# The last two experts of a 32-expert layer: rows brought to the tokens by one-hot products on chip

**Profile.** The page is one execution under the profiler, slowest core; times in us unless marked ns, Lnnn a source line. Parts: engine busy times, 40 slices in busy tenths (PEclk is TensorE's granted clock), DMA queues, the critical chain, the costliest instruction groups (busy, mean ns, idle before and its releaser), DMA issues.

```text
span 714.6 us, 11520 instructions
## 1 busy us (share of the span) xinstructions
PE 606.4 (85%) x4502; PEld 381.0 (53%) x4502; DVE 308.7 (43%) x777; ACT 183.0 (26%) x478; POOL 138.2 (19%) x175
## 2 busy tenths in 40 slices
PE   4869997999688899999998999599999787878740
PEld 2446654664456676656665879575555343334310
DVE  1321310112594564577463226665544433433228
ACT  1301000000484454534343114321211111111122
POOL 3030400022202232324420000212222212212110
PEclk9979999999889999999999998699999999999975
DMA  9999666896613669999997946789999999999944
GB/s 305 409 373 372 186 256 264 311 394 237 242 67 122 238 243 402 401 423 401 414 403 300 422 181 240 251 298 417 417 416 417 415 418 417 417 414 418 400 162 151
DMA packets 48747, 232.86 MB, mean 326 GB/s; under 512 B 6572, under 2 KB 6748, under 8 KB 32188
## 3 DMA queue, kind: packets, MB, share of 16 engines
q1 hardware_dynamic: 31242, 148.42, 52.4%
q0 software_dynamic: 14624, 77.41, 28.2%
q10 hardware_dynamic: 2834, 6.39, 2.5%
HBM read 221.35 MB, written 16.59 MB: 333 GB/s over the span
## 4 chain that ended last, share of the span: by engine, by line
PE 51%; DMA 21%; SPq 14%; DVE 6%; ACT 2%; issue 2%; ACTq 1%; POOL 1%; DVEq 0%; POOLq 0%
PE ps L1729 9%; DMA ring<-cache_moba_k,v_row 9%; PE ps L2032 8%; PE ps L1841 5%; PE ps L1937 5%; SPq L505 5%; SPq L504 5%; DMA ring<-w_in 4%; PE ps L1738 4%; PE ps L2041 3%; DMA ring<-w 3%; SPq L509 3%; DMA ring<-w_ada 3%; PE ps L1626 2%; PE ps L1861 2%
## 5 line engine op out<-in xcount | busy, mean ns | idle before, releaser
L2032 PE MATMUL ps<-ring,work 128*64 128x256 f32 x704 | 85.2, 398 | 17.0 <-DMA ring<-w 17.0
L2032 PEld LDWEIGHTS ps<-ring,work 128*64 128x64 f32 x704 | 52.2, 143 | 55.9 <-issue 21.0
L1729 PE MATMUL ps<-xh,ring 128*128 128x320 f32 x256 | 73.4, 446 | 6.8 <-DMA ring<-w_in 6.8
L1841 PE MATMUL ps<-cst,ring 128*128 128x128 f32 x512 | 61.0, 279 | 7.7 <-DMA ring<-cache_moba_k,v_row 3.7
L1513 DVE TENSOR_SCALAR work<-work 128x128 f32<-128x128 f32 x32 | 14.8, 462 | 117.7 <-ACT work L962 117.7
L1729 PEld LDWEIGHTS ps<-xh,ring 128*128 128x128 f32 x256 | 49.5, 196 | 29.1 <-DMA ring<-w_in 7.1
L1841 PEld LDWEIGHTS ps<-cst,ring 128*128 128x128 f32 x512 | 57.3, 143 | 13.0 <-DMA ring<-cache_moba_k,v_row 5.0
L1273 DVE COPY work<-ps 128x512 f32<-128x512 f32 x64 | 44.2, 692 | 21.9 <-PE ps L1841 21.9
L687 POOL DMA_INDIRECT scr_y<-work,y_row x32 | 31.3, 978 | 111.3 <-DVE work L1524 94.8
L861 ACT COPY work<-ps 128x512 f32<-128x512 f32 x64 | 37.2, 589 | 35.1 <-PE ps L1841 35.1
L2041 PE MATMUL ps<-ring,work 128*64 128x512 f32 x176 | 42.4, 604 | 0.0
(11 more groups left out here) (398 smaller groups left out, 893.8 us busy)
## 6 DMA issues: line engine op xcount, KB each, us to landing
ring<-w SPq DMA_DIRECT2D x66, 1024.0 KB, 22.5
ring<-w_ada SPq DMA_DIRECT2D x4, 4096.0 KB, 13.9
work<-w SPq DMA_DIRECT2D x15, 1024.0 KB, 22.9
xh<-w SPq DMA_DIRECT2D x10, 1024.0 KB, 22.5
ring<-w_ada SPq DMA_DIRECT2D x4, 2048.0 KB, 13.6
ring<-w_in SPq DMA_DIRECT2D x2, 4096.0 KB, 34.5
ring<-w_in SPq DMA_DIRECT2D x2, 2048.0 KB, 28.4
ring<-w_out SPq DMA_DIRECT2D x1, 4096.0 KB, 17.4
```

The lines of the kernel that those rows point to most:

```text
L1729: last = mm(ps[r % 4][:, 0:NT], wv[:, k, col:col + P], hT[:, k, :], start=(k == 0), stop=(k == KC - 1))
L1841: last = tp(ps[4 + k % 4][:, t * P:(t + 1) * P], kd[:, q, t, c * P:(c + 1) * P], ident)
L2032: last = mm(o, h_cur[:, par, c, :], w[:, c, f], start=(c == 0), stop=(c == KC - 1))
```

**Old kernel.**

| what | value |
|---|---|
| times of three runs | 711.53, 712.35, 715.75 us |
| the profiled execution (its span) | 714.6 us |
| mean granted TensorE clock | 0.937 of full speed |
| TensorE (PE) busy | 606.4 us, 85% |
| VectorE (DVE) busy | 308.7 us, 43% |
| DMA traffic | 232.86 MB, mean 326 GB/s |

**Computes.**

```python
# 320 tokens, each with two experts and two weights: 640 assignments
order = jnp.argsort(flat_e)                      # assignments sorted by expert
y = (silu(rows @ w1[e]) * (rows @ w3[e])) @ w2[e]   # per expert, D -> 256 -> D
contrib = y[dest] * flat_w[order][:, None]
moe = zeros((N, D)).at[tok_sorted].add(contrib)  # each token sums its two rows
x = x + gate * moe
out = rmsnorm(x, g_final)
```

**Change tried.** Only the rows of experts 0 to 29 (`SENT` = 30) go through `scr_y`; GpSimd writes zeros there for the rows of experts 30 and 31, early in the expert loop. Two one-hot matrices over rows and tokens, with the assignment weights in them, are formed by VectorE while the sorted rows are turned, are turned by TensorE between the first two experts and copied to SBUF by ScalarE (`from_late`). At the end TensorE multiplies them with the rows of experts 30 and 31, which stay in SBUF. For tiles 0 and 1 TensorE also adds the two loaded rows, through diagonal matrices of their weights. The order of the last experts on TensorE changes: out(29) stands ahead of turn(30) and hidden(31). `y_a` and `y_b3` move to the fourth expert slot. Some semaphores are renamed or merged.

```diff
-        y_a = region(0, 3 * D).rearrange("p (t d) -> p t d", t=3)
-        y_b3 = [region(3072, D), region(4096, D), region(17408, D)]
+        y_a = eslot[3][:, 0:3 * D].rearrange("p (t d) -> p t d", t=3)
+        y_b3 = [eslot[3][:, (3 + t) * D:(4 + t) * D] for t in range(3)]
...
+        FIN_BANKS = ((4, 5), (7, 0), (1, 2))
+        SENT = NE - 2
...
-            sp.wait_ge(S["pool_set"], 3)
+            sp.wait_ge(S["zero_dma"], 16 * 3)
             for par in range(2):
-                sp.wait_ge(S[f"y_dma{par}"], 16 * NE // 2)
+                sp.wait_ge(S[f"y_dma{par}"], 16 * SENT // 2)
...
+                if e == 6:
+                    pool.wait_ge(S["idx_mm"], 3)
+                    nc.gpsimd.memset(y_last, 0.0).then_inc(S["pool_set"], 1)
+                    pool.wait_ge(S["pool_set"], 3)
+                    for late in range(SENT, NE):
+                        pool.indirect_dma_start(y_halves, bass.IndirectOffsetOnAxis(y_row[:, late:late + 1], 0), y_last,
+                                                None, bounds_check=2 * ASSIGN - 1, oob_is_err=False
+                                                ).then_inc(S["zero_dma"], 16)
-            for e in range(NE - 4, NE):
+            for e in range(NE - 4, SENT):
                 store_block(e)
...
+            act.wait_ge(S["idx_mm"], 3)
+            for i in range(2):
+                nc.scalar.copy(from_late[i], ps[2 + i][:, 0:NT]).then_inc(S["r_a"], 1)
...
+            def late_matrix(i):
+                tt(to_late[i], at_rank[:, 0:3, :], of_late[:, 0:3, i:i + 1].broadcast_to([P, 3, BLK]), ALU.mult)
+                link(tt(late_part, at_rank[:, 3:6, :], of_late[:, 3:6, i:i + 1].broadcast_to([P, 3, BLK]), ALU.mult))
+                return tt(to_late[i], to_late[i], late_part, ALU.add)
             for j in range(NJ):
+                if j == 1:
+                    link(tt(of_late, A.rearrange("p a t n -> p (a t) n")[:, :, SENT:NE],
+                            wt.rearrange("p a t -> p (a t)").unsqueeze(2).broadcast_to([P, 6, 2]), ALU.mult))
+                    link(late_matrix(0))
...
+            late_matrix(1).then_inc(S["slot"], 1)
...
                 v.wait_ge(y_in[t], 32)
-                link(stt(a, b, tex[0:n, t:t + 1], a, ALU.mult, ALU.add))
-                link(stt(a, a, wt[0:n, 0, t:t + 1], g_of[t][0:n, :], ALU.mult, ALU.mult))
+                if i == 0:
+                    link(stt(a, b, tex[0:n, t:t + 1], a, ALU.mult, ALU.add))
+                v.wait_ge(S["fin_mm"], i + 1)
+                for hf in range(2):
+                    half = slice(512 * hf, 512 * hf + 512)
+                    rows = ps[FIN_BANKS[i][hf]][0:n, :]
+                    if i == 0:
+                        last = stt(a[:, half], a[:, half], wt[0:n, 0, t:t + 1], rows, ALU.mult, ALU.add)
+                    else:
+                        last = tt(a[:, half], rows, g_of[t][0:n, half], ALU.mult)
+                link(last)
+                if i == 0:
+                    link(tt(a, a, g_of[t][0:n, :], ALU.mult))
                 tt(x, x, a, ALU.add).then_inc(S["fin_x"], 1)
...
+            pe.wait_ge(S["slot"], 3)
+            pe.wait_ge(S["tabs"], 2)
+            for i in range(2):
+                for t, (t0, n) in enumerate(TILES):
+                    for hf in range(2):
+                        last = mm(ps[2 + i][BLK * hf:BLK * hf + BLK, t0:t0 + n], to_late[i][0:n, t, :],
+                                  const("ident", n)[:, 0:n], start=True, stop=True)
+            last.then_inc(S["idx_mm"], 1)
...
-            for e in range(LAST, NE):
+            for e in range(LAST, NE - 1):
                 pe_step(e)
+            step_out(NE - 3, 1, *place(NE - 3))
+            step_turn(NE - 2, 0)
+            step_hidden(NE - 1, 1, *place(NE - 1))
+            step_out(NE - 2, 0, *place(NE - 2))
             step_turn(NE - 1, 1)
-            step_out(NE - 2, 0, *place(NE - 2))
             step_out(NE - 1, 1, *place(NE - 1))
...
+            def add_sent(i, a, hf):
+                t = FIN_TILES[i]
+                y = (y_a[:, t, :], y_b3[t])[a]
+                mm(bank_of(i, hf), diag[t][a], y[:, 512 * hf:512 * hf + 512], start=(a == 0), stop=False)
+            def add_late(i, late):
+                t0, n = TILES[FIN_TILES[i]]
+                for hf in range(2):
+                    rows = slice(BLK * hf, BLK * hf + BLK)
+                    y = (y_st[:, 0, :], y_last)[late]
+                    last = mm(bank_of(i, hf), from_late[late][rows, t0:t0 + n], y[rows, :],
+                              start=(i == 0 and late == 0), stop=(late == 1))
+                return last
+            pe.wait_ge(S["pool_set"], 4)
+            pe.wait_ge(y_in[FIN_TILES[1]], 32)
+            add_sent(1, 0, 0)
+            pe.wait_ge(S["y_ev_a"], NE - 1)
+            pe.wait_ge(S["y_ev_v"], NE - 1)
+            add_late(0, 0)
+            pe.wait_ge(S["y_ev_a"], NE)
+            pe.wait_ge(S["y_ev_v"], NE)
+            add_late(0, 1).then_inc(S["fin_mm"], 1)
+            for a, hf in ((0, 1), (1, 0), (1, 1)):
+                add_sent(1, a, hf)
+            add_late(1, 0)
+            add_late(1, 1).then_inc(S["fin_mm"], 1)
+            pe.wait_ge(y_in[FIN_TILES[2]], 32)
+            for a in range(2):
+                for hf in range(2):
+                    add_sent(2, a, hf)
+            add_late(2, 0)
+            add_late(2, 1).then_inc(S["fin_mm"], 1)
```

More of the change, by code:

```diff
@@ L316, in trunk_kernel @@
         ranks = rt[:, 42:48]
-        at_rank = region(16384, 6 * BLK).rearrange("p (i m) -> p i m", i=6)
+        spent = cst[:, CONST["pick"][0]:CONST["pick"][0] + 512]
+        at_rank = spent[:, 0:6 * BLK].rearrange("p (i m) -> p i m", i=6)
+        diag = [[spent[:, P * (2 * t + a):P * (2 * t + a) + P] for a in range(2)] for t in range(2)]
+        of_late = rt[:, 100:112].rearrange("p (i n) -> p i n", i=6)
+        to_late = [region(15872 + 3 * BLK * i, 3 * BLK).rearrange("p (t m) -> p t m", t=3) for i in range(2)]
+        late_part = small[:, 384:384 + 3 * BLK].rearrange("p (t m) -> p t m", t=3)
+        from_late = [modT[:].rearrange("p m q -> p (m q)")[:, 0:NT], rstd[:, 0:NT]]
         row_val = region(16768, 192).rearrange("p (a t n) -> p a t n", a=2, t=3)
@@ L327, in trunk_kernel @@
         eps_col = rt[:, 253:254]
-        ov_mark, ov_mark2 = rt[:, 252:253], rt[:, 48:49]
+        ov_mark = rt[:, 252:253]
         start_i = sb("start_i", [1, NE], I32)
@@ L347, in trunk_kernel @@
         y_in = [sem(f"y_in{t}") for t in range(3)]
-        names = """fin_x fin_scaled v_row pool_set page_in c_exp ada_half ada_row mod_tp head_tp head_ev x_tp
+        names = """fin_x fin_mm ov_out ov_rows v_row pool_set page_in c_exp ada_half ada_row mod_tp head_tp head_ev x_tp
             x_ev_a x_ev_v sq_done ssq_done var_done sqrt_done mod_ev h_done fg_mm fg_v fg_a proj_mm proj_a
@@ L351, in trunk_kernel @@
             near_in tab_mm tab_rows logf_in logf_pre suf_mm suf_done pr_smm pr_max pr_exp pr_norm pr_tp
-            pr_pt pr_pv pr_out o_init q_zero q_set kt_tp kt_a kt_v pick_set cb_mm cb_done s_mm bias_set
+            pr_pt pr_pv pr_out o_init q_zero q_set kt_tp kt_a kt_v pick_set cb_done s_mm bias_set
             p_exp p_tp p_ev v_done o_set o_tp o_done wo_in wo_read
             vl hx osq ossq on_done osq_s ossq_s wo_mm wo_done sq2 ssq2 h2_normed h2_prompt r_mm
-            lg_ready sel_rdy rank_mm tabs slot idx_mm idx h_out htok_tp htok_ev g2_tp g2_ev sort_tp
+            lg_ready rank_mm tabs slot idx_mm idx h_out htok_tp htok_ev g2_tp g2_ev sort_tp
             sorted_a sorted_v h_mm h_exp hid hid_tp hid_t y_ev_a y_ev_v y_dma0 y_dma1 ov_in ov_hx ov_h ov_exp
-            ov_hid zero_dma fin_sq fin_sqrt fin_v fin_out r_a""".split()
+            ov_hid zero_dma fin_sqrt fin_v fin_out r_a""".split()
         S = {n: sem(n) for n in names}
@@ L687, in store_block @@
                 pool.indirect_dma_start(y_halves, bass.IndirectOffsetOnAxis(y_row[:, e:e + 1], 0),
-                                        y_last if e == NE - 1 else y_st[:, e % 2, :],
+                                        y_st[:, e % 2, :],
                                         None, bounds_check=2 * ASSIGN - 1, oob_is_err=False
@@ L702, in _ @@
             with pool.If(nov > 0):
-                for par in range(2):
-                    pool.wait_ge(S[f"y_dma{par}"], 16 * NE // 2)
+                pool.wait_ge(S["h_mm"], NE)
                 with pool.Fori(0, nov) as i:
@@ L707, in _ @@
                     nc.gpsimd.tensor_copy(h_cur[:, 0], h_sort[:, :, bass.ds(r, BLK)]).then_inc(S["ov_hx"], 1)
-                    pool.wait_ge(S["y_dma0"], i * 32 + 16 * (NE // 2) + 32)
-                nc.gpsimd.memset(rt[:, 49:50], 0.0).then_inc(S["pool_set"], 1)
+                    pool.wait_ge(S["ov_out"], i * 32 + 32)
                 for t, (_, n) in enumerate(TILES):
@@ L715, in _ @@
                                                 bounds_check=ASSIGN + MAXOV * BLK - 1, oob_is_err=False
```

(85 more changed lines are left out.)

**Effect.** The edit cost 1.1% of the run time.

The changed kernel takes 721.38 us (median of nine runs, 718.08 to 723.50); the kernel before, run beside it, took 712.72 us. The ratio is 1.0111 with a 95% interval of 1.0088 to 1.0134, so the change costs about 7.9 us. The profiled execution took 720.72 us, of which the span is 718.9 us.

What follows compares the result with a forecast made beforehand. Weight loads fill the span until 675.1 us, then one serial chain: first sum -3.4 us, later sums 1.2 us each if TensorE keeps up, about -5 at the end, +1.5 at the start; 709.0 us, 704.0 to 713.5 in 8 of 10.

Steps and rivals of the forecast that it cites:

- the price of a product: Final products on TensorE: 0.45 us per 512 columns, read from sixteen paired products in 3.65 us.
- TensorE keeping up: Final sums: the two after the first save 1.2 us each if TensorE keeps up; half clock gives back one.
- Some 2 us: TensorE's work between the arrival of tile 0's reloaded rows and the first sum, which starts near 692.5 us, not 695.9.
- these rows at 690.5 us: End of the kernel: the reloaded rows of tile 0 arrive at about 690.5 us, after evacuation ends near 689.6.
- its 4.28 us: Reload of stored rows at the end: 4.28 us for the load, after 2.59 us for the store's landing.
- Out(29) ahead of hidden(31): Last experts on TensorE: out(29) waits for weights until near 677.6 us, moving hidden(31) from 675.11 to about 679.7.
- the forecast 2 us late: Expert 31 ends near 688.8 us instead of 686.7, +2, because of the new order on TensorE.
- The start of the expert loop: One-hot matrices and twelve products between experts 0 and 1 delay slot releases by 1 to 3 us: +1.5.
- The rival named in the forecast: Final products all at half clock, start delay in full: about 714 us; no separate chance, slower by over 1% 0.07.

**Why the prediction was wrong.**

The forecast was a gain of about 3 us, to 709.0 us; measured were 721.38 against 712.72 us, a loss of about 7.9 us (ratio 1.0111).

**The main cause.** The final sums of two tiles, moved to TensorE, became the new chain at the end. TensorE worked 16.1 us, from 694.3 to 710.4 us, on these sums and on the rows of experts 30 and 31, where VectorE had done all three tiles from 695.9 to 708.7 us; after them the last tile still had two VectorE passes and the norm ahead. With these sums back on VectorE, tile by tile, and the one-hot rows kept, the kernel took 717.86 us and the ratio fell from 1.0111 to 1.0054: about half of the loss, 4 us, to which the two intervals leave some 3 us either way.

**The step that failed: the price of a product.** The forecast took 0.45 us for 512 columns, from sixteen instructions in 3.65 us that it read as sixteen products in pairs. A product of f32 is two instructions in this trace, so those were eight products, in pairs side by side on the two column halves, 0.91 us a pair. A product of stored rows is 128*128 in the trace and has no partner: 0.91 us at full clock, 2.05 us for the first at half clock. The forecast let the saving hang on TensorE keeping up, and it did not: the two stored rows of a tile in two halves are four products, 3.63 us, and they save one VectorE pass of 1.24 us. The passes taken off VectorE for tiles 0 and 1 gained nothing: from the first tile's sum behind TensorE to the last tile's end are 13.0 us (700.08 to 713.05), and the three tiles took 12.8 us before. Leaving these eight products out, so that the output lacks those rows, brought 717.88 us.

**The wait ahead of it.** "Some 2 us" of TensorE before the first sum were 5.7 us, all at a granted clock of 0.50. The clock had been 1.00 until 692 us, and TensorE had then stood idle 3.1 us for the reloaded rows of tile 0, which its first product needs. At full clock these products would have taken about 2.9 us, an estimate from the 0.91 us of one product and the 0.97 us of each of two pairs.

The forecast had these rows at 690.5 us; they landed at 694.2, 3.7 us later. Out(29), expert 29's output product, ended 2.0 us later than forecast (681.68 instead of 679.7), and from there to the rows went 12.5 us instead of 10.8. The store took 3.15 us instead of 2.59, and the load 5.81 instead of 4.28. There the forecast had the wrong row: its 4.28 us are a load of the tile of 64 tokens, which is issued first, and tile 0 has 128 tokens. Its load was no slower than in the kernel before, where it took 5.7 us too.

**What held, and gained nothing.** Out(29) ahead of hidden(31), expert 31's hidden product, was forecast to wait for its weights until 677.6 us; it began at 677.98. Expert 31's rows came at 691.95 instead of 687.4 us, more than the forecast 2 us late, since out(29) ran at half clock (3.7 us instead of 2); besides, the forecast's own terms for expert 31's end (679.7, 5.36, 2.6 and 1.8) add up to 689.5 us and not to the 688.8 it gave. But with the old order put back the time stayed at 720.56 us (ratio 1.0100): TensorE waited for the loads of tile 0, whose way through store and load starts from expert 29. Holding the clock up with idle products through the wait for weights brought expert 31's rows 3.3 us forward by the two profiles, and the time stayed at 721.31 us.

**The start of the expert loop.** The forecast was 1.5 us for the one-hot matrices. The profiles show 1.9 us between the first turned rows (where TensorE begins to turn the sorted rows, ahead of the experts) and the third expert's hidden product, of which 1.6 are the products; some 1 us of it is left at the start of hidden(31). The kernel before with only this early part added took 1.0021 of its time with the stores of zeros (interval 0.9990 to 1.0053) and 1.0035 without them (1.0004 to 1.0066): the size agrees with the forecast as far as these runs can tell, and the stores of zeros cost nothing that shows.

**The rival named in the forecast** was half clock through all final products and the start delay in full, 714 us. The clock was at one half for 5.7 of the 16.1 us only, which cost about 2.8 us by the estimate above. Without it TensorE's work would still have been some 13.3 us, so most of it is the number and length of the products; no run held the clock up there.

**What stays open.** By the times about 4 us (1.4 to 6.2) are left when the sums are back on VectorE. The early part explains 1.5 to 2.5 of them, with an interval that reaches down to nothing. Counted from the first turned rows, that run's profile is 2.8 us longer than that of the kernel before, and this has two parts: VectorE has four passes for each tile instead of three, 16.9 us in all instead of 12.8, and it begins 1.3 us earlier. The fourth pass was not run apart.

The Trainium skill, on the page "TensorE: Matmul & The Clock Gate", in the table of "Why this matters for your kernels", says that a product over few rows takes as long alone as one over all 128 and gains from others that run beside it. The trace fits that: at full clock two 64-row products of the late rows take 0.97 us as a pair (1.94 us for the eight instructions of two pairs), and one 128-row product takes 0.91 us; a 64-row product alone was not run.

**What to carry to other kernels.**

Price a product by its own shape and by how many instructions and partners it has in the trace, before moving a sum from VectorE to TensorE: here two f32 rows for each token, through diagonal matrices, took 3.63 us for a tile and saved a VectorE pass of 1.24 us. Price a load by the one that is waited for, with what is issued ahead of it, and not by the first of its kind. When a round trip is shortened for the last blocks only, ask what the blocks before them still wait for: here the loads of the other 30 experts' rows set the start, since TensorE's first product needed them. A product that needs no load can go first: where TensorE did not wait for the loads, the one-hot products began at 691.91 us instead of 696.27, by the two profiles; that order alone was not run.

**What the hardware showed beside that.**

In these runs a small store that was issued earlier did not land earlier while other traffic was still running. The chain of waits has the store of expert 29 at these starts and lengths: 683.25 and 3.15 us in the changed kernel, 681.37 and 4.95 us in the one whose VectorE sums every tile and has all first passes in front, and, with the idle products,

```profile
680.66 6.14 DMA scr_y<-work,y_row
```

so the three landed at 686.4, 686.3 and 686.8 us, as the traffic of the loads ran out (the rate fell from 279 GB/s at 676 to 678 us to 27 at 686 to 688 in the changed kernel). With the old order, where the last weights came 2.8 us later than in the kernel before, it was issued at 685.41 and landed at 690.1, when the rate was 47 GB/s (688 to 690). At the quiet end of the kernel before the last store took 2.59 us. The Trainium skill says on the page "DMA: Bandwidth & Descriptors", section "Queues, rings and completion order", that a semaphore increment lands only after every earlier write of that DMA engine, across its queues. The landings agree with that; which of the earlier transfers held the store is not shown.

TensorE's clock fell from 1.00 to 0.50 over a gap of 4.3 us (690.93 to 695.19) behind 14 us of nearly unbroken work, in the kernel with the idle products, and over one of 3.1 us in the changed kernel; each time the final products then ran some 5.7 us at one half. It need not have fallen when the work comes back: without the eight products of stored rows, behind a gap of 4.2 us (692.63 to 696.84), the first pair took 1.08 us, as at full clock, and the next two 1.85 and 1.98, the mean granted clock from 696 to 699.7 us being 0.75.
